# Block sums of W1 moved from VectorE to GpSimd, sums of h split half by half, post scale ahead of low o

**Trace summary.** One profiled execution on the slowest core, in us unless ns is written; L12 is line 12 of the kernel. 1 busy time (PEld: TensorE's weight loads), 2 busy tenths in 40 slices (PEclk: granted clock), 3 DMA queues, 4 the chain that ended last, 5 costly groups with the idle time before them and its releaser, 6 DMA issues.

```text
span 1225.8 us, 19655 instructions
## 1 busy us (share of the span) xinstructions
PE 1167.0 (95%) x7829; PEld 736.5 (60%) x7829; DVE 806.6 (66%) x1352; ACT 467.7 (38%) x862; POOL 183.5 (15%) x369
## 2 busy tenths in 40 slices
PE   4799999999889999999999999999999999999996
PEld 2456678878656555564574674664764754754753
DVE  4758593334855775787967666667677677667667
ACT  5564542433644344543332342232332422413432
POOL 2100000112232222110300211102001012001014
PEclk9799999999999999999999999999999999999999
DMA  9841111474243311311211212111021121121143
GB/s 315 288 160 35 52 62 36 151 233 138 91 140 119 104 53 52 104 35 35 70 36 35 69 35 69 36 49 55 35 70 35 36 69 36 35 70 35 36 155 155
DMA packets 75581, 104.77 MB, mean 85 GB/s; under 512 B 3448, under 2 KB 57949, under 8 KB 75485
## 3 DMA queue, kind: packets, MB, share of 16 engines
q1 hardware_dynamic: 75490, 103.53, 25.5%
HBM read 89.10 MB, written 14.42 MB: 84 GB/s over the span
## 4 chain that ended last, share of the span: by engine, by line
PE 54%; DVE 4%; issue 2%; ACT 1%; POOL 1%; POOLq 0%; ACTq 0%; DVEq 0%
PE bank L1556 54%; DVE region L2608 1%; DVE region L2695 1%; DVE small L797 1%; DVE stage L770 0%; ACT region L1159 0%; POOL small L970 0%; POOL small L1139 0%; DVE region L754 0%; DVE wlo L754 0%; DVE region L2573 0%; ACT region L814 0%; PE bank L1635 0%; DVE region L2698 0%; ACT region L746 0%
## 5 line engine op out<-in xcount | busy, mean ns | idle before, releaser
L1556 PE MATMUL bank<-whi,region 128*128 128x512 f16 (+1 forms) x1872 | 487.3, 346 | 9.2 <-DVE region L2558 4.3
L1556 PE MATMUL bank<-wlo,region 128*128 128x512 f16 (+1 forms) x936 | 324.1, 346 | 0.0
L1556 PEld LDWEIGHTS bank<-whi,region 128*128 128x128 f16 x1872 | 184.4, 98 | 171.7 <-DVE region L2558 5.2
L1556 PE MATMUL bank<-region,whi 128*128 128x320 f16 (+2 forms) x1280 | 261.7, 299 | 2.7 <-ACT region L1486 2.7
L1556 PE MATMUL bank<-region 128*128 128x384 f16 (+11 forms) x1410 | 207.5, 317 | 4.7 <-ACT region L1298 1.7
L1556 PE MATMUL bank<-region,wlo 128*128 128x256 f16 (+2 forms) x640 | 191.1, 299 | 0.0
L1556 PEld LDWEIGHTS bank<-region 128*128 128x128 f16 (+5 forms) x1410 | 131.2, 129 | 73.2 <-issue 11.3
L1556 PEld LDWEIGHTS bank<-region,whi 128*128 128x128 f16 x1280 | 125.0, 98 | 53.2 <-ACT region L1486 3.4
L1556 PEld LDWEIGHTS bank<-wlo,region 128*128 128x128 f16 x936 | 91.5, 98 | 76.3
L2698 DVE SCALAR_TENSOR_TENSOR region<-bank,small,region 128x512 f32<-128x512 f32 x126 | 92.0, 745 | 27.4 <-PE bank L1556 27.2
L1501 ACT ACTIVATE region<-region,small 128x320 f16<-128x320 f32 (+1 forms) x112 | 59.5, 531 | 107.3 <-DVE region L2679 107.3
(11 more groups left out here) (203 smaller groups left out, 1244.8 us busy)
## 6 DMA issues: line engine op xcount, KB each, us to landing
stage<-in_w_fc SPq DMA_DIRECT2D x32, 1024.0 KB, 5.4
stage<-in_w_ada SPq DMA_DIRECT2D x16, 1024.0 KB, 5.2
x_with_position<-region SPq DMA_DIRECT2D x18, 512.0 KB, 3.6
region<-x_with_position SPq DMA_DIRECT2D x18, 512.0 KB, 4.4
region<-in_w_ada SPq DMA_DIRECT2D x8, 1024.0 KB, 11.3
stage<-in_w_in SPq DMA_DIRECT2D x8, 1024.0 KB, 5.5
out_dram<-region SPq DMA_DIRECT2D x9, 512.0 KB, 2.6
region<-in_x_sample SPq DMA_DIRECT2D x8, 512.0 KB, 9.5
```

The lines of the kernel that those rows point to most:

```text
L1556: return nc.tensor.matmul(out, lhsT, rhs, start=start, stop=stop, skip_group_check=True)
```

**Old kernel.**

| | before |
|---|---|
| median of 3 runs (lowest to highest) | 1227.56 us (1226.87 to 1229.64) |
| the profiled execution: own time, span | 1227.56 us, 1225.8 us |
| TensorE busy | 1167.0 us, 95% |
| VectorE busy | 806.6 us, 66% |
| ScalarE busy | 467.7 us, 38% |
| GpSimd busy | 183.5 us, 15% |
| mean granted TensorE clock | 0.991 |

**Task.**

```python
h = _rmsnorm(x, g_pre_mix) * (1 + sc_m) + sh_m
z = h @ w_in                                   # q, k, v, g, low-rank decays, u
o = bidirectional gated linear attention       # 4 heads, chunks of positions
y = jnp.concatenate([o, fourier_mix(u)], axis=-1) @ w_out
x = x + gt_m * _rmsnorm(y, g_post_mix)
h = _rmsnorm(x, g_pre_mlp) * (1 + sc_f) + sh_f
f = jnp.square(jax.nn.relu(h @ w_fc1)) @ w_fc2
x = x + gt_f * _rmsnorm(f, g_post_mlp)
```

**Patch.** The four block sums of each half of W1 go from VectorE's stream to GpSimd's, where all eight stand behind both scales of the group and ahead of the scales of W2. The high and low parts of the sums of h are ordered half by half. In the loop before the MLP `post` is cut into the scale of the banks (`post`) and the residual add (`add_x1`), and for most tiles `low_o` goes between them; ScalarE's copies of the high part of h are cut into halves around a row of squares.

```diff
--- before.py
+++ after.py
@@ -334,7 +334,7 @@
     OPERANDS = ("A22", "A11", "A12", "S1", "S3", "S2", "S4")
     BLOCK_SUMS = ("S1", "S3", "S2", "S4")
 
-    T_SPLITS = [(0, "T2"), (0, "T1"), (0, "T3"), (1, "T2"), (1, "T1"), (1, "T3"), (0, "T4"), (1, "T4")]
+    T_SPLITS = [(u, what) for u in range(2) for what in ("T2", "T1", "T3", "T4")]
 
     J_DOWN = (3, 4, 0, 1, 2, 5, 6, 7, 8)
 
@@ -758,16 +758,16 @@
             else:
                 ins.then_inc(s_blo, 1)
 
-        def block_sum(dve, g, x, what, t=0):
+        def block_sum(pool, g, x, what, t=0):
 
             c = chunk_no(w1_split(g, x))
             room, a, b, op = {"S1": ("A22", "A21", "A22", ALU.add), "S3": ("A21", "A11", "A21", ALU.subtract),
                               "S2": ("A11", "A22", "A11", ALU.subtract), "S4": ("A12", "A12", "A11", ALU.subtract)}[what]
             if room in OPERANDS:
-                dve.wait_ge(s_blo, operand_low_no(g, x, room) + 24 * t)
+                pool.wait_ge(s_blo, operand_low_no(g, x, room) + 24 * t)
             if what != "S1":
-                dve.wait_ge(s_bsum, block_sum_no(g, x, what) - 1 + 16 * t)
-            nc.vector.tensor_tensor(w1_block(c, room), w1_block(c, a), w1_block(c, b), op).then_inc(s_bsum, 1)
+                pool.wait_ge(s_bsum, block_sum_no(g, x, what) - 1 + 16 * t)
+            nc.gpsimd.tensor_tensor(w1_block(c, room), w1_block(c, a), w1_block(c, b), op).then_inc(s_bsum, 1)
 
         def h2_block_of(what, u):
 
@@ -1123,6 +1123,9 @@
             def group(g, t):
                 for x in range(2):
                     ff_up_scale(g + 1, x, t)
+                for x in range(2):
+                    for what in BLOCK_SUMS:
+                        block_sum(pool, g + 1, x, what, t)
                 for n in range(2):
                     ff_down_scale(w2_split(g + 1, n), g + 1, t)
 
@@ -1390,8 +1393,8 @@
                 act.wait_ge(s_qrs, s + 1)
                 nc.scalar.activation(yb, x1[:, j, :], ACT.Copy, scale=qrs[:, s:s + 1]).then_inc(s_2x, 1)
 
-            def high_2(s):
-                for h in range(2):
+            def high_2(s, halves=(0, 1)):
+                for h in halves:
                     B.wait_read(act, ("x2", s, h))
                     ks = slice(4 * h, 4 * h + 4)
                     nc.scalar.activation(HT2h[:, b_order[s], ks, :], h2[:, b_order[s], ks, :], ACT.Copy).then_inc(s_2h, 1)
@@ -1440,9 +1443,11 @@
                     c = 4 * s + HK * hp
                     squares(B.take(act, ("o", s, hp))[:, 0:HK * DV], oss[:, c:c + HK], s_oss, DV)
                 if s >= X_LAG:
-                    high_2(s - X_LAG)
+                    high_2(s - X_LAG, (0,))
                 if s >= W_LAG:
                     squares_w(s - W_LAG, 1)
+                if s >= X_LAG:
+                    high_2(s - X_LAG, (1,))
                 if s < 2:
                     put_gates(2 * s)
                     put_gates(2 * s + 1)
@@ -1472,13 +1477,13 @@
                 u, what = T_SPLITS[i]
                 act.wait_ge(s_tsum, 2 - u)
                 if what == "T4":
-                    act.wait_ge(s_tlo, 3 * u + 2)
+                    act.wait_ge(s_tlo, 4 * u + 2)
                 nc.scalar.activation(h2_block_of(what, u)[0], h2_sum_room(what, u), ACT.Copy).then_inc(s_thi, 1)
 
             def copy_product(g, n, room, what, t):
                 bank = banks[n % 2]
-                if g == 1 and n == 0 and room == "p1":
-                    act.wait_ge(s_tlo, len(T_SPLITS))
+                if g == 1 and n < 2 and room == "p1":
+                    act.wait_ge(s_tlo, 4 if n == 0 else len(T_SPLITS))
                 done = 4 * (g - 1) + n + 8 * t
                 act.wait_ge(s_prod, product_no(g, n, what) + 56 * t)
                 if g > 1 or n >= 2:
@@ -2557,6 +2562,10 @@
                     cs = slice(512 * n, 512 * n + 512)
                     V.scalar_tensor_tensor(out=yb[:, cs], in0=bank[:], scalar=pcf[:, 2 * s + n:2 * s + n + 1],
                                            in1=gates[0][:, v, cs], op0=ALU.mult, op1=ALU.mult).then_inc(A.read(key), 1)
+
+            def add_x1(s):
+
+                j = b_order[s]
                 for n in range(2):
                     A.wait_read(dve, ("wo", s, n))
                 dve.wait_ge(s_x1[j], 16)
@@ -2610,10 +2619,14 @@
             w0, F = len(zin), ff_split
             scores(0)
             for s in range(NT):
-                if s >= 1:
+                if s == NT - 1:
                     low_o(s - 1)
                 if s >= X_LAG:
                     post(s - X_LAG)
+                if 1 <= s < NT - 1:
+                    low_o(s - 1)
+                if s >= X_LAG:
+                    add_x1(s - X_LAG)
                 if s + 1 < NT:
                     scores(s + 1)
                 if s == 1:
@@ -2638,11 +2651,13 @@
                     chunk_scale(F + s - 6)
             low_o(NT - 1)
             post(NT - 2)
+            add_x1(NT - 2)
             up_one(0)
             up_one(1)
             chunk_low(dve, F + 1)
             modulate_2(NT - 2)
             post(NT - 1)
+            add_x1(NT - 1)
             up_one(2)
             up_one(3)
             for q in range(4, 8):
@@ -2704,10 +2719,6 @@
                 for what in names:
                     operand_low(dve, g, x, what, t)
 
-            def block_sums(g, x, names, t):
-                for what in names:
-                    block_sum(dve, g, x, what, t)
-
             def down_rest(g, t):
                 for n in range(2):
                     for p in range(1 - n, NT):
@@ -2721,10 +2732,6 @@
                             chunk_max(dve, w1_split(g + 1, e - 3), t)
                         if e == 5:
                             operands_low(g + 1, 0, OPERANDS[0:3], t)
-                        if e == 6:
-                            block_sums(g + 1, 0, BLOCK_SUMS[0:2], t)
-                        if e == 7:
-                            block_sums(g + 1, 0, BLOCK_SUMS[2:4], t)
                         if e == 8 and g == 0:
                             sum_low(1)
                             sum_low(2)
@@ -2739,8 +2746,6 @@
                             sum_low(7)
                         if e == (14 if g == 0 else 12):
                             operands_low(g + 1, 1, OPERANDS[0:3], t)
-                        if e == (15 if g == 0 else 13):
-                            block_sums(g + 1, 1, BLOCK_SUMS, t)
                         if e == 16:
                             chunk_max(dve, w2_split(g + 1, 0), t)
```

**Outcome.** The edit cost 5.8% of the run time.

| | before | after |
|---|---|---|
| median of 4 runs (lowest to highest) | 1227.36 us (1226.87 to 1229.64) | 1299.1 us (1298.38 to 1299.39) |
| ratio, 95% interval | | 1.0579 (1.0561 to 1.0596), slower |
| span of the profiled execution | 1225.8 us | 1297.6 us |
| TensorE busy | 1167.0 us | 1182.4 us |
| VectorE / GpSimd busy | 806.6 / 183.5 us | 786.9 / 248.7 us |

The account below looks back on a forecast made before the run. TensorE was taken to set the MLP's time, at most four down tiles ahead of VectorE's drains. 1227.6 us plus 70 of waits minus 2.5 returned gave 1295 us, between 1275 and 1318; slower 93%, same 3%, faster 4%.

Parts of the forecast that it names:

- TensorE can run only four down tiles ahead of VectorE, and that slack is used up: MLP: VectorE stands still before e = 10; TensorE, at 2.6 us a tile, has run e = 10 to 13 by 852.4 us.
- The wait of 0.55 us for a drain: MLP before the change: TensorE was said to wait already 0.55 us for VectorE's drain of e = 6.
- A wait of 10 us in each of 7 groups, 70 us: MLP: TensorE waits 9.8 us and some tenths until e = 10 is drained at 862.2 us; 70 us over 7 groups.
- The further tenths for a second drain: MLP: some tenths of a us more per group, TensorE waiting for the drain behind S2 and S4.
- A clock that falls would add some us: TensorE's clock falling in the waits would add some us, not included in the 1295 us.
- The sums of the second half cost nothing: MLP: these sums come while TensorE is behind and should cost nothing more.
- 2 to 3 us return from the loop ahead of the MLP: Of TensorE's 4.3 us of waits for the bank drained by `post`, perhaps 2 to 3 us return.
- It would be 1224 us if GpSimd got through its scales some 10 us sooner: Other-side case: without VectorE's work beside it GpSimd is sooner, four banks cover the wait, only the loop's 4 us count; faster 4%.
- the latter lies off the path: The split of the sums of h was said to lie off the path; no term in the sum.

**Why the prediction was right.**

The change makes the kernel slower by 71.7 us (1227.36 to 1299.1 us; 1295 was predicted), and the main cause is the place of the block sums of the first half of W1. In GpSimd's program order they stand behind the scales of both halves, so they come late for VectorE, which runs in order and stands still for 13.8 us ahead of them in the group that was read line by line. Meanwhile it drains no down tiles, and TensorE, four banks ahead, waits 8.0 to 9.9 us in each of 7 groups, 60.5 us in all. With the sums of the first half alone on GpSimd the kernel took 1299.3 us, the whole loss; with those of the second half alone it took 1224.5 us, none of it.

Point by point:

- *TensorE can run only four down tiles ahead of VectorE, and that slack is used up.* Right. TensorE stopped 23.1 us after the group's first maximum reached GpSimd; 22.9 us had been worked out. VectorE stood still at the forecast place, between the drains of the tiles e = 9 and 10. The wait of 0.55 us for a drain that was read before the change was a weight load's; TensorE's matmuls showed none for a drain there.
- *A wait of 10 us in each of 7 groups, 70 us.* Right in its mechanism and too large: 60.5 us, and 58.2 us more than before. GpSimd was through its scales 26.2 us after the group's first maximum and not 27.6, and the first two of its additions of 128x512, which are the ones on the path, took 1.3 us each and not the 1.45 doubled from 128x256. VectorE's low parts beside these additions took 1.10 and 1.43 us in place of 0.70, which gave some of that back. The further tenths for a second drain did not come: there was one wait in each group.
- *A clock that falls would add some us.* It was named but left out of the sum, so it counted there as nothing: the first matmuls after each such wait ran at 1.2 GHz in place of 2.4 (0.43 us apart, then 0.216), and TensorE's busy time in the MLP rose from 614.7 to 628.2 us, 13.5 us. It fills the gap that the smaller waits had left (58.2 us for 70), so the closeness of 1295 to 1299 is partly luck.
- *The sums of the second half cost nothing.* Right: with these alone on GpSimd the waits of TensorE in the MLP were 4.8 us, 2.6 of them issue, against 5.2 before.
- *2 to 3 us return from the loop ahead of the MLP.* Right in sign, probably too large. With all sums back on VectorE and the rest of the change kept, the kernel was about 1.5 us faster than before by the ratio of the runs (interval 0.1 to 2.9). In the changed kernel TensorE's matmuls waited 2.9 us for the bank drained by `post`, where they had waited 4.3:

```profile
PE bank L1561 <- DVE region L2563: 2.9, 3, 1.1
```

- *It would be 1224 us if GpSimd got through its scales some 10 us sooner.* It was through them 1.4 us sooner in the group that was read, which is too little. Where the order was changed instead, each half of the sums behind its own scale, the kernel took 1266.2 us: the first half came in time, the scale of the second half came late, and VectorE waited for that.

What stays open: the 1.5 us were not divided between the edits in the loop and the new order of the sums of h, so that the latter lies off the path was not tested by itself. Nor is it shown why the kernel with the second half alone on GpSimd was 2.6 us faster than the one with all sums on VectorE.

**What to carry to other kernels.**

Before work goes to an idle engine, look at where in that engine's program order it will stand, and compare the time at which it is done there with the time at which an engine that runs in order asks for it. The engine that drains TensorE's banks must not ask for anything that can come later than the banks cover: here four tiles of 2.6 us. And count a wait of TensorE with the half-speed matmuls behind it: here waits that grew by 58.2 us cost 71.7.

**What was not expected of the hardware.**

- The clock's price did not follow the length of the wait. Waits of 58.2 us more cost 13.5 us of slower matmuls; with each half of the sums behind its own scale, waits of 24.8 us more (27.5 against 2.7) cost 13.7. Of the seven longer waits there, those of 2.88 and 2.95 us were followed by matmuls at full speed, the other five, of 2.92 to 4.03 us, by matmuls at half speed, at once or 1 us later.
- VectorE's low part of 128x512, which reads two tiles in SBUF, took 1.10 and 1.43 us beside GpSimd additions and 0.70 to 0.75 us alone. GpSimd's 56 additions of 128x512 took 1.26 to 1.71 us, half of them no more than 1.27. The Trainium skill, "SBUF — State Buffer", section "Who interferes with whom", says that a VectorE instruction with two SBUF inputs contends with a GpSimd instruction that reads SBUF; these numbers agree, and do not show how the two shared the time.
